# A hybrid layer step on one core: where a stream's last weighted sums, their joining and its turn stand in the prompt attention's list of fillers

### What does this kernel compute?

```python
def _fox_attention(q, k, v, c_q, c_k, past):
    ...
    def block(args):
        q_blk, cq_blk, q_pos = args
        s = jnp.einsum('bqhd,bkhd->bhqk', q_blk, k).astype(jnp.float32) * scale
        s = s + cq_blk.astype(jnp.float32).transpose(0, 2, 1)[..., None] - ckT
        s = jnp.where(k_pos[None, :] <= q_pos[:, None], s, NEG_INF)
        p = jax.nn.softmax(s, axis=-1)
        return jnp.einsum('bhqk,bkhd->bqhd', p.astype(v.dtype), v)
...
def _layer(...):
    xn = _rmsnorm(x, norm1_g)
    z = xn @ w_in
    ...
    q = _rmsnorm(q.reshape(B, T, N_HEADS, HEAD_DIM), q_norm_g)
    k = _rmsnorm(k.reshape(B, T, N_HEADS, HEAD_DIM), k_norm_g)
    ...
    attn = _fox_attention(q, k_all, v_all, c_all[:, P:], c_all, P)
    attn_y = attn.reshape(B, T, D_ATTN) @ w_attn_out
    x = x + (jax.nn.sigmoid(g_rnn) * rnn_y + jax.nn.sigmoid(g_attn) * attn_y) @ w_o
    x = x + _hier_moe(_rmsnorm(x, norm2_g), ...)
```

### What does the change do?

Five entries of the table move, for every pair. The weighted sum of chunk 3 goes from step 19 (second list) to step 16 (second list), that of chunk 4 from step 20 to step 17, ahead of the turn "qk0" of the next pair's batch 1; the joining goes from step 21 to step 18, ahead of the maximum 0 of the next pair; the turn "o" goes from step 23 to step 21. No operation is added or dropped. As the two banks are handed out in this order, "sw" 3 and "sw" 4 now use the places behind "qk0" 0, "qk0" 1 uses the place behind them, and "rows" 0 and "qk1" 0 and 1 come one place later, behind "o".

```diff
-             15: ((("sp", 4),), (("out", 2),)), 16: ((("qk0", 0),), ()), 17: ((("qk0", 1),), (("mean", 1),)),
-             18: ((("max", 0), ("w", 0)), ()), 19: ((("max", 1),), (("sw", 3), ("root", 1))),
-             20: ((("max", 2), ("sw", 4)), (("w", 1),)), 21: ((("max", 3),), (("sum", 0), ("w", 2))),
-             22: ((("rows", 0),), (("qk1", 0),)), 23: ((("qk1", 1),), (("o", 0), ("norm", 2)))}
+             15: ((("sp", 4),), (("out", 2),)), 16: ((("qk0", 0),), (("sw", 3),)), 17: ((("sw", 4), ("qk0", 1)), (("mean", 1),)),
+             18: ((("sum", 0), ("max", 0), ("w", 0)), ()), 19: ((("max", 1),), (("root", 1),)),
+             20: ((("max", 2),), (("w", 1),)), 21: ((("max", 3),), (("o", 0), ("w", 2))),
+             22: ((("rows", 0),), (("qk1", 0),)), 23: ((("qk1", 1),), (("norm", 2),))}
```

### What did one profiled run look like?

The page is one execution under the profiler, slowest core; times in us unless marked ns, Lnnn a source line. Parts: engine busy times, 40 slices in busy tenths (PEclk is TensorE's granted clock), DMA queues, the critical chain, the costliest instruction groups (busy, mean ns, idle before and its releaser), DMA issues. The chain is left out here.

```text
span 2689.4 us, 36710 instructions
## 1 busy us (share of the span) xinstructions
PE 2231.5 (83%) x11080; PEld 1734.3 (64%) x11080; DVE 1322.9 (49%) x1548; ACT 1118.0 (42%) x1528; POOL 216.0 (8%) x294
## 2 busy tenths in 40 slices
PE   4469898898988976899899769989629999999991
PEld 2447676676766754899788669945416666666660
DVE  5333544535455354311455522211338877788874
ACT  3223443434434332311466521101117776677760
POOL 0210211202012010000111100000020000000002
PEclk9779999999999978999999989989759999999995
DMA  2210211202021020310465431160058999999986
GB/s 86 66 40 10 73 32 49 72 9 81 25 56 56 9 57 10 120 44 27 133 186 179 144 123 39 39 232 1 1 207 325 374 355 365 352 363 366 367 304 236
DMA packets 207373, 377.29 MB, mean 140 GB/s; under 512 B 20765, under 2 KB 128457, under 8 KB 207225
## 3 DMA queue, kind: packets, MB, share of 16 engines
q1 hardware_dynamic: 184936, 302.07, 33.4%
q0 software_dynamic: 18784, 61.92, 7.3%
q10 hardware_dynamic: 3584, 12.58, 1.2%
HBM read 301.87 MB, written 74.66 MB: 140 GB/s over the span
## 5 line engine op out<-in xcount | busy, mean ns | idle before, releaser
L2145 DVE TENSOR_TENSOR e_w_lo<-e_raw,e_w_hi 128x2048 fp32r<-128x2048 f32 x192 | 437.7, 2289 | 128.8 <-ACT e_w_hi L2072 122.1
L2072 ACT CAST e_w_hi<-e_raw 128x2048 fp32r<-128x2048 f32 x192 | 366.4, 1911 | 164.0 <-DMA e_raw<-w_down_e 71.6
L101 PE MATMUL proj_ps<-w_qkv_hi,xh 128*128 128x384 f32 x544 | 232.4, 427 | 24.9 <-PEq L286 19.2
L103 PE MATMUL proj_ps<-w_qkv_hi,xl 128*128 128x384 f32 x544 | 186.9, 344 | 0.0
L102 PE MATMUL proj_ps<-w_qkv_lo,xh 128*128 128x384 f32 x544 | 186.8, 343 | 0.0
L1157 PE MATMUL out_ps<-mT 128*128 128x512 f32 (+3 forms) x384 | 170.9, 528 | 3.7 <-DVEq L84 2.9
L101 PEld LDWEIGHTS proj_ps<-w_qkv_hi,xh 128*128 128x128 f32 x544 | 106.6, 196 | 52.1 <-issue 45.5
L1684 PE MATMUL m_prod<-m_w_o,mT 128*128 128x512 f32 (+1 forms) x288 | 127.5, 602 | 10.9 <-DMA m_w_o<-w_o 10.9
L1356 ACT ACTIVATE mT<-st_ps 128x512 f32<-128x512 f32 x192 | 93.7, 488 | 101.7 <-PE st_ps L1142 46.6
L101 PE MATMUL e_gate_ps<-e_w_hi,e_xT_hi 128*96 128x512 f32 x256 | 105.9, 414 | 25.9 <-issue 15.5
L1498 DVE TENSOR_REDUCE neg_part<-max_ps 128x1 f32<-128x512 f32 (+3 forms) x128 | 75.3, 589 | 88.7 <-PE max_ps L1083 43.1
(11 more groups left out here) (403 smaller groups left out, 5283.9 us busy)
## 6 DMA issues: line engine op xcount, KB each, us to landing
e_raw<-w_gate_e SPq DMA_DIRECT2D x64, 1024.0 KB, 14.4
e_raw<-w_up_e SPq DMA_DIRECT2D x64, 1024.0 KB, 14.6
e_raw<-w_down_e SPq DMA_DIRECT2D x64, 1024.0 KB, 13.7
slot_x<-zrows POOLq DMA_DIRECT2D x48, 440.0 KB, 6.3
e_x<-slot_x SPq DMA_DIRECT2D x33, 384.0 KB, 11.9
w_raw<-w_in SPq DMA_DIRECT2D x24, 512.0 KB, 4.4
slot_y<-e_y ACTq DMA_DIRECT2D x32, 384.0 KB, 6.1
slot_y<-zrows POOLq DMA_DIRECT2D x24, 352.0 KB, 9.5
```

Source lines behind the costliest of these rows:

```text
L101: nc.tensor.matmul(out, a_hi, b_hi, start=start, stop=False)
L103: return nc.tensor.matmul(out, a_lo, b_hi, start=False, stop=stop)
L2072: sc.copy(w_hi[u][:, :], w.raw[c][:, :]).then_inc(wh_ready, 1)
L2145: v.tensor_tensor(w_lo[u][:, :], w.raw[c][:, :], w_hi[u][:, :], ALU.subtract).then_inc(wl_ready, 1)
```

### How long did it take before?

| | before |
|---|---|
| runs, median (lowest to highest) | 2681.16 us (2663.84 to 2688.73) |
| profiled execution's own time | 2690.92 us |
| its span | 2689.4 us |
| TensorE (PE) busy | 2231.5 us, 83% |
| VectorE (DVE) busy | 1322.9 us, 49% |
| ScalarE (ACT) busy | 1118.0 us, 42% |
| GpSimd (POOL) busy | 216.0 us, 8% |
| mean granted clock of TensorE | 0.932 |

### Did it help?

The kernel now needs 1.3% more time.

The changed kernel took 2726.7 us (median of 4 runs, 2696.3 to 2728.3) against 2684.94 us for the kernel before (2663.84 to 2694.25); the ratio is 1.0133, with a 95% interval of 1.0083 to 1.0182. The profiled execution took 2725.23 us.

A forecast was written before the change was run, and what follows sets the result against it. The prediction took TensorE to bound the pairs: -4.2 + 2 + 4.5 = +2.3 us a pair, times seven +16 us, less 3 us in the last pair, +13 us on 2681 us: 2693 us, range 2669 to 2710 us.

The forecast's parts named there:

- The joining ahead of the maximum: Step 18: ten small VectorE operations ahead of maximum 0, slowed beside GpSimd's weight remainder, add 4.5 us of wait a pair.
- The banks: Step 17: "sw" 4 and then "qk0" 1 wait for banks that VectorE reads late; put at 2 us a pair.
- The pair's end: Turn "o" no longer waits; next pair's scores start about 4.2 us sooner, though ScalarE's table load may keep up to 1 us.
- The clock: At the pair's end, a short spell at the lower clock was included in the 4.2 us gained; none was added elsewhere.
- The seventh boundary: Last of seven pair ends, counted like the others: turn's wait 3.5 us each, net +2.3 us a pair, +16 us together.
- The last pair: No fillers for a next pair there; the final division starts about 3 us sooner, -3 us.
- The strongest way to the other side: Joining escapes GpSimd, costing TensorE only 1.5 us; bank wait under 1 us; pairs gain 2 us each, time 2664 us.

### Why the prediction missed

The forecast was 2693 us, 12 us over the 2681 us then known, with a range of 2669 to 2710 us. Measured were 2726.7 us, 1.3% over the 2684.94 us of the kernel before. The direction was right, the size was not.

"The attention" is here the stretch from VectorE's joint minimum of the stream's score chunks (L1572, once a pair) in the first pair to the one in the eighth: 779.8 us before, 827.3 us after, each from one trace. The forecast had 2.3 us a pair and 16 us for its seven boundaries; it was 47.5 us.

**The main cause.** The joining, small operations of VectorE that took 4.1 us together in a typical pair, was put ahead of the read of maximum 0, for which TensorE stands waiting. The wait for the maxima rose from 23.1 to 54.5 us in the attention, and for maximum 0 from 1.20 to 5.54 us in a typical pair. With the joining cut to one copy and all else as in the change, the attention went from 827.3 back to 793.6 us and the whole to 2689.8 us. The second cause is the earlier place of the weighted sums of chunks 3 and 4: with both put behind the turn of the next pair's batch 1, the attention was 807.1 us. With both of these edits at once it was 785.6 us, against 779.8 us before the change. Around both causes the slow clock adds: the same 3447 matmuls took 690.2 us for 673.0 us.

That the joining comes first holds for taking the two out of the changed kernel. Added one at a time to the kernel before, the weighted sums cost 41.1 us of attention (26.6 us of the whole time) and the joining with the turn 27.7 us (8.2 us of the whole time); from the 27.7 us the gain of the turn's wait, 24.2 us, is already taken off.

**The joining ahead of the maximum: right.** 4.5 us of further wait a pair were forecast, and 5.54 less 1.20, 4.34 us, were measured. (The operations are nine, not ten: four on the scales, five on the parts.) The reason given also held: beside GpSimd's remainder of the weights (L977, 2.33 us) one joining operation on 128x5 elements took 1.89 us, and in the seventh pair, which has no such remainder, 0.23 us; there TensorE waited 3.88 us and not 5.54. The Trainium skill, page "GPSIMD Engine Reference", section "1. Specifications", says that GpSimd shares its SBUF interfaces with VectorE and contends with VectorE's instructions that run in a two-port performance mode or have two SBUF inputs. The traces agree: with the joining put right behind maximum 0, a reduction from PSUM took its usual 0.29 us at the start of such a remainder, and the next operation, with two SBUF inputs of 128x5, took 2.12 us and ended within 0.05 us of it.

**The banks: right as a wait, wrong as a cost.** Two PSUM banks are used by turns, and in step 17 two uses now wait for theirs. The forecast was 2 us a pair, since chunk 4's weighted sum must wait until VectorE has read batch 0's turn behind a reciprocal of 3.35 us. The waits are 1.54 and 0.50 us. But the weighted sums moved alone made the attention 41.1 us longer, 21.2 us of it longer matmuls at the low clock and 8.4 us a further wait, for the bank of the turned rows.

**The pair's end: mis-sized.** At a pair's end TensorE waited for the bank in which it turns the joined result; with the turn in an earlier step 4.2 us a pair were to come back. That wait of 3.76 us did go, 24.2 us in seven pairs. The forecast let ScalarE's table load keep up to 1 us of that; in fact TensorE, now early, waits 2.0 to 2.3 us in five pairs and 1.1 us in a sixth (11.7 us in total) for the first exponential, behind a table load of 1.28 us and the 1.23 us of issue ahead of it. These stood in the trace before as well, with the load ending at 522.1 us, and could have been set against the earlier scores. From the third pair's last weighted sum to the next joint minimum the kernel won 2.8 us, not 4.2.

**The clock: the step that failed.** The forecast counted the end of the low clock behind the old wait as a gain and put the low clock behind the new waits at nothing. The new waits have it too. From the third pair's joint minimum to its last weighted sum the kernel lost 8.8 us, where 6.5 us (2 and 4.5) were forecast: TensorE's idle time grew by 6.3 us, nearly as forecast, and its matmuls took 23.74 us for 21.18 us, 2.6 us that the sum did not have. With the 2.8 us won behind it that is a loss of 6.0 us, where 2.3 us were forecast. The Trainium skill, page "TensorE: Matmul & The Clock Gate", section "What's actually happening", has the array at 1.2 GHz as the idle state and at 2.4 GHz as the busy one; by that, a wait that is moved takes its slow spell along, and the trace agrees (a granted clock of 0.52 from 526.58 to 530.58 us, in the last part of the wait of 5.54 us and behind it, where the maximum's matmul took 0.55 us and not 0.36).

**The seventh boundary: counted like the others.** The forecast took the turn's wait as 3.5 us in each of seven pairs. Six had 3.75 to 3.80 us to win and the seventh only 1.50 us. Its stretch, from the seventh pair's joint minimum to the eighth's, grew from 98.5 to 108.0 us, where 2.3 us were forecast; the six others grew by 38.0 us together.

**The last pair: mis-sized.** The final division was to start 3 us sooner. It started 17.7 us behind its joint minimum and not 18.9, 1.2 us sooner.

**The strongest way to the other side** was that the joining escapes GpSimd and costs 1.5 us, and that the bank waits are under 1 us. Neither came: one operation of the joining was held in the first six pairs, and took 1.65 to 1.90 us, and the bank waits were 2.0 us.

What stays open: how the loss splits between waits and clock. The two were never changed apart; 30.3 us of idle time and 17.2 us of longer matmuls is what one trace shows. The span of the profiled executions rose by less than the attention (34.3 us against 47.5) because the expert stage, which the change does not touch, was 16.4 us shorter; why it was is not shown.

### What carries over to other kernels?

Pulling work ahead to remove a wait at the end of a chain pays only if that work is not put in front of a read for which the bottleneck engine already waits; look first at the waits of the place moved to. Sum the waits of every place that a move touches, the next engine behind the freed wait included, and allow for slow matmuls behind each new wait. Where two buffers are used by turns, an item put between two others changes whom each later one waits for.

### What was not expected of the hardware?

The low clock does not follow the length of a wait alone. In the changed kernel the waits of 1.54 and 0.50 us in step 17 left the clock at 1.00; in the kernel with only the two weighted sums moved nearly the same waits (1.58 and 0.50 us) were followed by 0.57 in the next 4 us, and the projection's matmuls took 0.52 us for 0.34. So pairs of the same kernel can differ: with the joining cut to one copy the stretch from the third joint minimum to the fourth took 113.4 us and the next 115.9 us, and the windows have the granted clock at 1.00 and 0.96:

```profile
498.30:611.67 113.37, 97.09 (x520) 74.03 (x519) 52.17 (x91) 48.03 (x108) 15.48 (x19) 1.00 0.17 48
611.67:727.60 115.93, 101.42 (x520) 76.89 (x519) 52.17 (x91) 48.03 (x108) 15.50 (x19) 0.96 0.17 47
```

The same 520 matmuls took 4.3 us more in the second, 1.8 us of which the idle time took up.
